# Two adaLN weight slices computed during the routing instead of during the retention, with a new order of the first experts' weight slots

**Profile.** The page is one execution under the profiler, slowest core; times in us unless marked ns, Lnnn a source line. Parts: engine busy times, 40 slices in busy tenths (PEclk is TensorE's granted clock), DMA queues, the critical chain, the costliest instruction groups (busy, mean ns, idle before and its releaser), DMA issues.

```text
span 724.2 us, 8452 instructions
## 1 busy us (share of the span) xinstructions
PE 597.5 (82%) x3472; PEld 396.5 (55%) x3472; DVE 260.8 (36%) x529; ACT 165.0 (23%) x306; POOL 113.3 (16%) x89
## 2 busy tenths in 40 slices
PE   3799999999999899999997469998888888787400
PEld 3579999888888644544554445554444444443100
DVE  1441248350504443515677627321111111111067
ACT  5333531122221322201111112111111111111143
POOL 0134623333332000010000011010000000000140
PEclk9899999999999999999999569999999999989855
DMA  7985133033032698379106829999999999998273
GB/s 284 387 305 175 40 117 117 0 117 115 2 117 81 245 354 307 119 257 350 60 30 251 330 78 377 423 422 421 422 419 423 419 421 420 422 423 347 63 276 145
DMA packets 50001, 182.52 MB, mean 252 GB/s; under 512 B 5445, under 2 KB 5493, under 8 KB 37161
## 3 DMA queue, kind: packets, MB, share of 16 engines
q1 hardware_dynamic: 37688, 150.78, 52.9%
q0 software_dynamic: 6192, 20.15, 7.8%
q10 hardware_dynamic: 6080, 11.02, 4.3%
HBM read 170.89 MB, written 14.19 MB: 256 GB/s over the span
## 4 chain that ended last, share of the span: by engine, by line
PE 63%; DMA 21%; DVE 7%; SPq 3%; ACT 3%; issue 2%; ACTq 0%; POOL 0%; DVEq 0%; POOLq 0%
DMA ring<-in_w_up_e 13%; PE bank L924 9%; PE bank L926 9%; PE bank L925 9%; PE bank L1094 9%; PE bank L1170 9%; DMA arena_ab<-in_w_up_e 5%; PE bank L1190 4%; PE bank L883 3%; DMA x<-in_x_sample 1%; PE bank L1111 1%; PE bank L1162 1%; SPq L447 1%; SPq L443 1%; PE bank L1044 1%
## 5 line engine op out<-in xcount | busy, mean ns | idle before, releaser
L1170 PE MATMUL bank<-ring,arena_ab 128*64 128x256 f32 x416 | 111.7, 430 | 30.1 <-DMA ring<-in_w_up_e 28.7
L1174 PE MATMUL bank<-ring,arena_ab 128*64 128x256 f32 x416 | 111.7, 430 | 0.0
L1170 PEld LDWEIGHTS bank<-ring,arena_ab 128*64 128x64 f32 x416 | 62.9, 155 | 83.0 <-DMA ring<-in_w_up_e 42.4
L1264 DVE TENSOR_TENSOR arena_ab<-arena_ab,bank 64x256 f32<-64x256 f32 x32 | 19.5, 610 | 193.1 <-ACT arena_ab L812 193.1
L533 POOL TENSOR_TENSOR w_lo<-ring,w_hi 128x1024 fp32r<-128x1024 f32 x25 | 61.3, 2454 | 112.5 <-ACT w_hi L672 112.5
L924 PE MATMUL bank<-xn_hi,w_hi 128*128 128x320 f32 x192 | 61.5, 320 | 3.2 <-DVE xn_lo L1264 3.1
L924 PE MATMUL bank<-w_hi,xn_hi 128*128 128x512 f32 x160 | 63.2, 395 | 0.0
L1174 PEld LDWEIGHTS bank<-ring,arena_ab 128*64 128x64 f32 x416 | 62.9, 155 | 0.0
L925 PE MATMUL bank<-w_lo,xn_hi 128*128 128x512 f32 x160 | 62.8, 393 | 0.0
L926 PE MATMUL bank<-w_hi,xn_lo 128*128 128x512 f32 x160 | 62.8, 392 | 0.0
L926 PE MATMUL bank<-xn_hi,w_lo 128*128 128x320 f32 x192 | 60.1, 313 | 0.0
(11 more groups left out here) (223 smaller groups left out, 873.4 us busy)
## 6 DMA issues: line engine op xcount, KB each, us to landing
ring<-in_w_gate_e SPq DMA_DIRECT2D x26, 1024.0 KB, 26.1
ring<-in_w_up_e SPq DMA_DIRECT2D x26, 1024.0 KB, 29.0
ring<-in_w_down_e SPq DMA_DIRECT2D x26, 1024.0 KB, 28.1
ring<-in_w_ada SPq DMA_DIRECT2D x11, 2048.0 KB, 12.2
ring<-in_w_in SPq DMA_DIRECT2D x6, 2048.0 KB, 8.4
expert_out_rows<-arena_ab ACTq DMA_DIRECT2D x64, 128.0 KB, 7.1
arena_ab<-in_w_gate_e SPq DMA_DIRECT2D x6, 1024.0 KB, 27.9
arena_ab<-in_w_up_e SPq DMA_DIRECT2D x6, 1024.0 KB, 30.5
```

The lines of the kernel that those rows point to most:

```text
L1170: pe.matmul(bank[2 + p_][0:BLK, 0:DE], lhs, w_gate(s)[:, kt, :], start=(kt == 0), stop=(kt == KT - 1))
L1174: last = pe.matmul(bank[2 + p_][BLK:2 * BLK, 0:DE], lhs, w_up(s)[:, kt, :], start=(kt == 0), stop=(kt == KT - 1))
L1264: return dve.tensor_tensor(out, in0, in1, op)
```

**Starting point.**

| | us |
|---|---|
| time, median of 3 runs (lowest to highest) | 724.87 (724.36 to 725.55) |
| the profiled execution, its time | 726.14 |
| the profiled execution, its span | 724.2 |
| TensorE busy in the span | 597.5 |
| VectorE busy | 260.8 |
| ScalarE busy | 165.0 |
| GpSimd busy | 113.3 |
| moved by DMA | 182.52 MB, mean 252 GB/s |

**Computes.**

```python
def modulation(cvec, w, b, dtype):
    h = jax.nn.silu(cvec) @ w + b
    return jnp.split(h.reshape(cvec.shape[0], 1, 6 * D_MODEL), 6, axis=-1)

def block(x, mod, s_f0, s_b0, is_grid, p):
    sh1, sc1, g1, sh2, sc2, g2 = mod
    xn = rmsnorm(x, norm_mix_g) * (1 + sc1) + sh1
    m, s_f, s_b = mixer(xn, w_in, conv_w, w_out, ...)      # conv + retention, then w_out
    x = x + g1 * m
    xn = rmsnorm(x, norm_ffn_g) * (1 + sc2) + sh2
    x = x + g2 * hier_moe(xn, w_rg, b_rg, w_re, b_re, w1, w3, w2)
    return x, s_f, s_b

def hier_moe(xn, ...):          # 4 groups of 8 experts: top-1 group, top-2 experts in it
    ...
    def expert_step(acc, inp):  # 32 experts, hidden width 256
        w1e, w3e, w2e, ge = inp
        hid = jax.nn.silu(t @ w1e) * (t @ w3e)
        return acc + ge[:, None] * (hid @ w2e), None
```

**Change tried.** Slices 10 and 11 leave the retention. The other slices are spread over the tiles, two in the first and one in each of the others. Slice 10 is multiplied after the last output projection, slice 11 after the last router product, each with its bias added on TensorE from a small new load, in banks 2 and 3; ScalarE writes their pair of rows to DRAM. Their row copy to all partitions (`rows_back(3)`) is issued after the third gather. The first experts take the slots in the order 1, 2, 0, 4, 3. Slots 0 and 3 now hold slices 10 and 11 until these are used, so expert 2 waits for slice 10's row, and experts 3 and 4 wait until the first two gathers have landed. VectorE waits for the write of pair 3 before it evacuates the first gathered rows, since the buffers overlap.

```diff
-MOD_TURNS = ((4, 5), (6, 7), (8, 9), (10,), (11,))
+MOD_TURNS = ((4, 5), (6,), (7,), (8,), (9,))
+LATE_MODS = (10, 11)
-E_SLOTS = (0, 3, 1, 2, 4)
+E_SLOTS = (1, 2, 0, 4, 3)
...
             sp.wait_ge(new_out, 32)
-            sp.wait_ge(mod_out, 16 * 4)
-
-            for c in range(4):
+            for c in range(3):
+                sp.wait_ge(mod_out[c], 16)
                 sp.wait_ge(rows_in[c], 16)
...
             for n in range(EXPERTS):
-                if n < RING:
+                if n < NSLOT and e_slot[n] < RING:
 
                     released(sp, e_slot[n], FIRST_EXPERT_ITEM)
-                elif n == RING:
-
+                    if n >= 3:
+                        sp.wait_ge(xe_in[0], 16)
+                        sp.wait_ge(xe_in[1], 16)
+                    if e_slot[n] in (0, 3):
+                        sp.wait_ge(modrow_mm, 7 if e_slot[n] == 0 else 8)
+                elif n < NSLOT:
+
+                    sp.wait_ge(xe_in[0], 16)
+                    sp.wait_ge(xe_in[1], 16)
                     sp.wait_ge(xs_out, 16 * NT)
...
             rows_back(0)
+            pool.dma_start(b_late, a["b_ada"].rearrange("a (s n) -> (a s) n", n=SL)[LATE_MODS[0]:LATE_MODS[0] + 2, :]).then_inc(b_late_in, 16)
             pool.dma_start(g_ffn, a["norm_ffn_g"].partition_broadcast(P)).then_inc(gffn_in, 16)
+            pool.wait_ge(mod_out[2], 16)
             rows_back(2)
+            pool.wait_ge(mod_out[1], 16)
             rows_back(1)
-            mod_rows_out(3)
-            pool.wait_ge(mod_out, 16 * 4)
-            rows_back(3)
...
                 gather_rows(q_ % 2, idx[:, q_:q_ + 1])
+                if q_ == 2:
+                    pool.wait_ge(mod_out[3], 16)
+                    rows_back(3)
...
+            def late_mod_sum(n):
+                act.wait_ge(mod_mm, LATE_MODS[n] + 1)
+                act.activation(late_sum[n], bank[2][:, :], ACT.Copy).then_inc(mod_ev, 1)
+
+            def late_mod_row(n):
+                act.wait_ge(modrow_mm, LATE_MODS[n] - ADA_FIRST + 1)
+                act.activation(late_row[96:98, n, :], bank[3][96:98, :], ACT.Copy).then_inc(modrow_ev, 1)
...
+                if t == NT - 1:
+                    late_mod_sum(0)
                 for half in range(2):
                     act.wait_ge(xn2T_mm, 2 * t + half + 1)
...
+            late_mod_row(0)
+            late_mod_sum(1)
+            late_mod_row(1)
+            act.wait_ge(modrow_ev, ADA_ALL - ADA_FIRST)
+            act.dma_start(mod_rows[3].rearrange("s (h n) -> s h n", h=2), late_row[96:98, :, :]).then_inc(mod_out[3], 16)
...
             pe.wait_ge(yT_ev, NT)
-            pe.wait_ge(modrow_ev, ADA_ALL - ADA_FIRST)
+            pe.wait_ge(modrow_ev, LATE_MODS[0] - ADA_FIRST)
...
+            def late_mod(n):
+
+                s = LATE_MODS[n]
+                if n == 0:
+                    pe.wait_ge(x1_ready, 2 * (NT - 1))
+                    pe.wait_ge(b_late_in, 16)
+                pe.wait_ge(mod_ev, s)
+                landed(pe, N_IN + s)
+                w = wide(N_IN + s)
+                pe.matmul(bank[2][0:32, :], k("sel_bias")[0:2, 32 * n:32 * n + 32], b_late, start=True, stop=False)
+                for kt in range(KT):
+                    j = kt % 4
+                    last = pe.matmul(bank[2][32 * j:32 * j + 32, :], cs[:, kt, :], w[:, kt, :],
+                                     start=(0 < kt < 4), stop=(kt >= 4))
+                last.then_inc(mod_mm, 1)
+
+            def late_mod_row(n):
+
+                s = LATE_MODS[n]
+                pe.wait_ge(mod_ev, s + 1)
+                pe.wait_ge(modrow_ev, s - ADA_FIRST)
+                pe.matmul(bank[3][96:98, :], k("sel_pair"), late_sum[n], start=True, stop=True).then_inc(modrow_mm, 1)
+
+            late_mod(0)
             router_T(NT - 1)
             slots(NT - 3)
             ranks(NT - 2)
+            late_mod_row(0)
             router(NT - 1)
+            late_mod(1)
             slots(NT - 2)
             ranks(NT - 1)
             slots(NT - 1)
+            late_mod_row(1)
...
             row_table()
             tt(rt[:, 60:65], rt[:, 170:175], rt[:, 165:170], ALU.subtract).then_inc(exp_in, 1)
+            dve.wait_ge(mod_out[3], 16)
             for half in range(2):
                 dve.wait_ge(xe_mm, half + 1)
                 rows_evacuate(0, half)
```

More of the change, by code:

```diff
@@ L177, in layer @@
         modrow = tail[2][:, 0:1024].rearrange("p (h n) -> p h n", h=2)
+        late_sum = [tail[0][:, 0:512], tail[3][:, 0:512]]
+        b_late = tail[3][0:2, 512:1024]
         stat = sb("stat", [P, 4, NT])
@@ L229, in layer @@
         rows = [arena_b[:, 2 * D * c:2 * D * c + 2 * D].rearrange("p (s n) -> p s n", s=2) for c in range(4)]
+        late_row = arena_b[:, 1024:2048].rearrange("p (h n) -> p h n", h=2)
         xn2T = arena_b[:, 8192:10240].rearrange("p (b k t) -> p b k t", b=2, k=KT)
@@ L281, in layer @@
         mod_mm, mod_ev, modrow_mm, modcol_mm, modrow_ev, mod_out = (sem(n) for n in (
-            "mod_mm", "mod_ev", "modrow_mm", "modcol_mm", "modrow_ev", "mod_out"))
+            "mod_mm", "mod_ev", "modrow_mm", "modcol_mm", "modrow_ev", "mod_out0"))
+        mod_out = [mod_out] + [sem(f"mod_out{c}") for c in range(1, 4)]
+        b_late_in = sem("b_late_in")
         rows_in = [sem(f"rows_in{c}") for c in range(4)]
@@ L561, in mod_rows_out @@
                 pool.wait_ge(modrow_ev, 2 * c + 2)
-                pool.dma_start(mod_rows[c].rearrange("s (h n) -> s h n", h=2), modrow[32 * c:32 * c + 2, :, :]).then_inc(mod_out, 16)
+                pool.dma_start(mod_rows[c].rearrange("s (h n) -> s h n", h=2), modrow[32 * c:32 * c + 2, :, :]).then_inc(mod_out[c], 16)
             def rows_back(c):
@@ L571, in _ @@
             pool.wait_ge(o_mm, NT)
-            pool.wait_ge(mod_out, 16 * 3)
+            pool.wait_ge(mod_out[0], 16)
             rows_back(0)
+            pool.dma_start(b_late, a["b_ada"].rearrange("a (s n) -> (a s) n", n=SL)[LATE_MODS[0]:LATE_MODS[0] + 2, :]).then_inc(b_late_in, 16)
             pool.dma_start(g_ffn, a["norm_ffn_g"].partition_broadcast(P)).then_inc(gffn_in, 16)
+            pool.wait_ge(mod_out[2], 16)
             rows_back(2)
+            pool.wait_ge(mod_out[1], 16)
             rows_back(1)
-            mod_rows_out(3)
-            pool.wait_ge(mod_out, 16 * 4)
-            rows_back(3)
             for t in range(NT):
```

**After the run.** The kernel now needs 0.6% more time.

| | before | after |
|---|---|---|
| median of 6 runs each, us | 725.53 | 730.36 |
| lowest to highest, us | 724.36 to 726.62 | 727.9 to 730.75 |
| the profiled execution, its time | 726.14 | 730.34 |
| its span | 724.2 | 728.5 |

The ratio of after to before is 1.006, 95% interval 1.0041 to 1.0078. A second set of runs of both kernels gave 729.64 against 726.27 us, a ratio of 1.0038 (1.002 to 1.0057). So the loss is clear of the noise, and its size is between 3.4 and 4.8 us by the medians of the two sets. The forecast of 726.6 us was counted from 724.87 us, the median of the three runs of the kernel before that were known then.

A forecast was written before the change was run, and what follows sets the result against it. The prediction took DMA to bound the experts: DMA full 16.7 us earlier, against 14.9 us for two experts, 2.5 for the row copy and 1 for early gathers. Sum +1.7 us, 726.6 us, range 721 to 732.

The forecast's parts named there:

- a small loss: Whole kernel: +1.7 us, near 726.6 us; slower with 0.47, within 0.2% with 0.26, faster by over 0.2% with 0.27.
- two more experts to be moved once DMA is full: Experts' stage: 29 instead of 27 experts follow once DMA runs full; two are 6.3 MB, 14.9 us at 422 GB/s.
- The gain in the retention: TensorE's chain in the retention: a second slice in a turn costs 4.6 us; two of them leave, about 9 us.
- The cost in the routing: Routing: row 0 and slice 11 stand between short dependent steps, some at half clock; 1.5 us put on the path.
- Slice 10's products: Before the routing: slice 10 lands in TensorE's wait for the last second norm and is nearly free.
- the first gather came 5.95 us earlier: End of the routing: the first gather was to land near 415.5 us, against 422.9 us before.
- DMA was full from 420.9 us: Start of the experts' full stretch: DMA runs full from about 419 us, 16.7 us earlier than before.
- The price of the late bytes: Experts' full stretch: experts 3 and 4, formerly loaded while DMA had room, cost 14.9 us at 422 GB/s.
- early gathers: Ahead of the experts: two early gathers lose their empty DMA, a cost of about 1 us.
- The copy of the last modulation rows to all partitions: Experts' full stretch: the row copy of pair 3, 1 MB, moves into it and costs 2.5 us.
- The way to the other side: Routing: late products keep TensorE's clock up, nothing added to the path, DMA full 3 to 5 us earlier; 722 us.
- The gathers had no competitor before: Gathers at the end of the routing: no competing load before either, so the later requests buy nothing there.

**Why the prediction was right.**

The experts' stage is bound by DMA, and the change took the weights of two experts out of a stretch in which DMA had room and put them into that stage. That is the main cause. With the requests of the fourth and fifth experts made late in the original kernel, and nothing else changed, it took 732.91 us instead of 725.5. With the fourth expert's request made early again in the changed kernel, it took 722.35 us instead of 730.36, less than the original. So the other part of the change, the two late slices with the slot order that goes with them, brings time by itself, and the late requests take it back and more. The changed kernel took 730.36 us, 1.006 of the original.

The working of the prediction has two moments: the one from which DMA runs without a gap, and the landing of the last weights. Between them lies the time for the bytes that are left.

- The forecast was a small loss, 726.6 us with a range of 721 to 732, and the reason given was the one that held: two more experts to be moved once DMA is full. It was a lean and no more, with 0.47 on a loss. The loss came out at 4.3 us of span where 1.7 were forecast, and the changed kernel's median lies 3.8 us above 726.6.
- The gain in the retention, forecast as 9 us, was 9.5 us at the start of the output projection (310.74 to 301.20 us).
- The cost in the routing was the term most off: 1.5 us were put on the path, and 3.6 us came. Slice 10's row took 1.80 us on the chain. Slice 11's products, 5.4 us with their bias, run while VectorE makes the last tile's choice and outlast it; the stretch from the router product to the last ranks grew from 5.3 to 7.0 us. Slice 10's products were nearly free, as forecast: they ran in TensorE's wait for the last second norm. So the first gather came 5.95 us earlier, not 7.5, and DMA was full from 420.9 us (419 forecast), 14.6 us earlier than before (16.7 forecast).
- Those 14.6 us are not all a gain of the moved slices. In the original kernel with only the two requests made late, DMA was full 8.8 us earlier than in the original itself (426.7 instead of 435.5 us), because the late weights fill a gap behind the gathers. The moved slices brought the other 5.8 us. The forecast put both into one term.
- The price of the late bytes: 14.9 us for two experts and 1 us for early gathers were forecast, 15.9 together. From the moment when DMA is full to the landing of the last weights the original took 234.4 us, and 251.0 us with only the requests made late: 16.6 us more. By themselves the late requests so cost 16.6 - 8.8 = 7.8 us.
- The copy of the last modulation rows to all partitions, 1 MB, was priced at 2.5 us. With the copy cut to one partition the changed kernel was 2.8 us faster (726.84 against 729.64 us; 3.1 us without one execution of 1221.69 us), and the full stretch in its trace was 2.5 us shorter (250.8 against 253.3 us).
- Sum as measured: -14.6 + 16.6 + 2.5 = +4.5 us; the landings of the last weights lie 4.4 us apart and the spans 4.3 us. Against the +1.7 us forecast, 2.1 us are missing in the first term, most of it by the routing, and 0.7 us in the second.
- The way to the other side, that the late products keep TensorE's clock up through the routing, did not come. Windows of the kernel after (start and end us, length, busy time of TensorE, its weight load, VectorE, ScalarE and GpSimd with counts, granted clock, DMA share, GB/s), and below them the routing's window of the kernel before:

```profile
385.10:388.70 3.60, 3.60 (x30) 1.28 (x30) 1.94 (x5) 1.35 (x3) 0.00 (x0) 1.00 0.69 248
388.70:392.40 3.70, 0.10 (x4) 0.00 (x0) 3.67 (x3) 0.60 (x1) 0.00 (x0) 0.83 1.02 430
392.40:401.30 8.90, 8.88 (x39) 6.61 (x39) 3.57 (x20) 1.78 (x3) 0.53 (x1) 0.50 0.58 225
401.30:408.30 7.00, 7.00 (x31) 2.19 (x30) 3.54 (x20) 0.60 (x1) 0.00 (x0) 0.50 0.81 338
```

```profile
401.90:409.00 7.10, 7.05 (x40) 6.56 (x40) 3.62 (x21) 2.48 (x3) 0.53 (x1) 0.50 0.76 288
```

  Slice 10 ran at the full 2.4 GHz, then TensorE stood still for 3.6 us until the norm was done. The granted clock of that wait is 0.83, and the routing behind it ran at 1.2 GHz, as it did before.
- "The gathers had no competitor before" held: with the late requests alone the first gather took 4.01 us, 4.26 us without them. It holds only for the original's times, though. In the changed kernel without the waits the fifth expert's weights were asked for at 413.01 us, on top of the gather of 412.79 us and with the fourth expert's load just ending, and the gather took 7.85 us. There the wait does protect something, and the two versions, 722.65 us without both waits and 722.35 us with the fifth expert's alone, cannot be told apart.

**What to carry to other kernels.**

Where a stage streams at DMA's limit, its end is the moment from which DMA runs without a gap plus the bytes still to come, and this can be read from one line of GB/s and from the requests' times; a weight load in an idle stretch ahead of that stage is free, and a request held back out of it is paid in full unless it fills another gap. Here both happened: the fifth expert's weights held back alone moved into a later gap, and the last weights landed at 669.86 us instead of 669.88; with the fourth expert's held back as well they landed at 677.73 us. If something short and latency-bound, such as a gather, must be kept from a bulk load, hold back only the request that would meet it, and ask for all that can land before it. Work that is moved into a wait is free only as far as that wait goes: look at what stands behind it on the same engine, and at the clock it will find there.

**What the runs showed that I had not expected.**

- TensorE was busy 8.88 of 8.90 us and then 7.00 of 7.00 us at half clock, and the clock was not given back. A stretch in which TensorE looks full by busy time can still stay at 1.2 GHz.
- A small gather beside a 3 MB load that was asked for 0.2 us after it, and with the load before that just ending, took 7.85 us against 4.23 us alone, and delayed the next request by 3.6 us. With only the ending load beside it, it took 5.17 us.
- DMA held 420 to 423 GB/s for twelve slices of the page, 218 us. The Trainium skill, DMA: Bandwidth & Descriptors, section Where 436 GB/s comes from, gives 435 GB/s as the ceiling of the ports and about 358 as the share of one core at HBM; this trace stays under the first and lies above the second.
